# Nine instead of eight FFN slab pairs by the seven-product scheme, with two sums of weights per group made in DRAM and x read in by columns

### What is the reference?

```python
def first_block(x, p, norm_w, w_in, ...):
    h = x
    u = rmsnorm(h, norm_w)
    proj = jnp.einsum('bsd,dc->bsc', u, w_in)          # 2048 -> 8200 columns
    ...                                                # mLSTM, HGRN2, w_out, gate
def second_block(x, ...):
    ...
    merged = jax.nn.sigmoid(g_a) * (y_a @ w_up_a) + jax.nn.sigmoid(g_b) * (y_b @ w_up_b)
    x = x + merged @ w_o
    h = rmsnorm_2(x, ffn_norm_g)
    hid = h @ w_ffn_in                                 # 2048 -> 2 * 5632
    gate, up = hid[..., :5632], hid[..., 5632:]
    x = x + (jax.nn.silu(gate) * up) @ w_ffn_out       # 5632 -> 2048
    ple = p @ w_ple
    x = x + jax.nn.sigmoid(rmsnorm_2(x, ple_norm_g) @ w_ple_gate) * ple
```

### What does the change do?

Slab 6 of the FFN joins the groups (nine in the FFN, eleven in all), which leaves slabs 0 and 3 as standard, and every FFN group but the last has ten standard pieces. The sums for M5, like those for M7, are now made in DRAM (44 sums of 1 MB instead of 20, at places listed in SUM_AT), and r1 is loaded with the finished sum for M5; M1 reads its block through the ring of half pieces; only M4's sum is still accumulated into r1. The host hands over x also by columns, together with the norm's gain: x_stage is loaded in eight parts, each ahead of a weight piece, ScalarE and VectorE split it to hi and lo, and TensorE transposes nothing there. The first piece is loaded in two halves and its products are put in the order in which the operands come. The rows of x are loaded after the eighth piece, and their squares, the variance and the evacuation of the first slab come later. Some starts inside the first stage are shifted by one piece. The diff, cut to its core:

```diff
@@ -85,25 +86,27 @@
 MERGE_LAST = [("uA", 3), ("uB", 3)]
 MERGE_S = [1, 3]
 M_GROUPS = len(MERGE_S)
+MERGED_AT = (1, 4, 6)
 BLOCKS = [
     (1, [("gB", 0), ("uB", 0), ("gA", 2)]),
     (3, [("uA", 1), ("uB", 1), ("uA", 2), ("gB", 2), ("uB", 2)]),
-    (1, [("gate", 3), ("up", 3)]),
-    (2, [("gate", 6), ("out", (0, 1), 0)]),
-    (4, [("out", (0, 1), 2), ("up", 6)]),
-    (5, [("out", (3, 2), 0), ("out", (3, 2), 2, 0, 4)]),
-    (7, [("out", (3, 2), 2, 4, 8), ("out", (6, 4), 0)]),
-    (8, [("out", (6, 4), 2), ("out", (5, 7), 0, 0, 4)]),
-    (9, [("out", (5, 7), 0, 4, 8), ("out", (5, 7), 2)]),
+    (1, [("gate", 3), ("up", 3, 0, 0, 2)]),
+    (2, [("up", 3, 0, 2, 8), ("out", (0, 1), 0, 0, 4)]),
+    (4, [("out", (0, 1), 0, 4, 8), ("out", (0, 1), 2, 0, 6)]),
+    (5, [("out", (0, 1), 2, 6, 8), ("out", (3, 2), 0)]),
+    (6, [("out", (3, 2), 2), ("out", (4, 5), 0, 0, 2)]),
+    (7, [("out", (4, 5), 0, 2, 8), ("out", (4, 5), 2, 0, 4)]),
+    (8, [("out", (4, 5), 2, 4, 8), ("out", (6, 7), 0, 0, 6)]),
+    (9, [("out", (6, 7), 0, 6, 8), ("out", (6, 7), 2)]),
     (10, [("out", (8, 9), 0), ("out", (8, 9), 2)]),
 ]
-FILLS = [(0, 2, 0, 0, "d"), (0, 5, 0, 1, "d"), (1, 2, 1, 0, "d"), (1, 5, 1, 1, "d"), (2, 3, 3, 0, "d"), (2, 6, 3, 1, "d"),
-         (2, 8, 2, 0, "e"), (2, 11, 2, 1, "e"), (3, 11, 6, 0, "e"), (4, 1, 6, 1, "d"), (4, 3, 4, 0, "d"), (4, 6, 4, 1, "e"),
-         (5, 3, 5, 0, "d"), (5, 6, 5, 1, "e"), (5, 8, 7, 0, "e"), (5, 10, 7, 1, "e"), (6, 7, 8, 0, "e"), (6, 10, 8, 1, "e"),
-         (7, 1, 9, 0, "d"), (7, 1, 9, 1, "a"), (8, 1, 10, 0, "d"), (8, 2, 10, 1, "a")]
+FILLS = [(0, 2, 0, 0, "d"), (0, 4, 0, 1, "d"), (1, 2, 1, 0, "d"), (1, 4, 1, 1, "d"), (2, 7, 3, 0, "e"), (2, 9, 3, 1, "e"),
+         (3, 1, 2, 0, "d"), (3, 3, 2, 1, "d"), (4, 3, 4, 0, "d"), (4, 6, 4, 1, "e"), (4, 8, 5, 0, "e"), (5, 0, 5, 1, "d"),
+         (5, 9, 6, 0, "e"), (6, 1, 6, 1, "d"), (6, 3, 7, 0, "d"), (6, 6, 7, 1, "e"), (7, 6, 8, 0, "e"), (7, 8, 8, 1, "e"),
+         (8, 1, 9, 0, "d"), (8, 1, 9, 1, "a"), (9, 1, 10, 0, "d"), (9, 2, 10, 1, "a")]
 FILLS = [(c + M_GROUPS, *x) for c, *x in FILLS]
-HID_T = {0: 0, 1: 1, 2: 1, 3: 0, 4: 1, 5: 0, 6: 0, 7: 1, 8: 0, 9: 1, 10: 2}
-HID_S = [0, 1, 0, 1, 2, 0, 1, 2]
+HID_T = {0: 0, 1: 1, 2: 1, 3: 0, 4: 0, 5: 1, 6: 0, 7: 1, 8: 0, 9: 1, 10: 2}
+HID_S = [0, 1, 0, 2, 1, 0, 2, 1, 0]
 OUT_LAST = 10
 S_GROUPS = len(BLOCKS)
 S_ORDER = [(m, q) for m in ("M1", "M2", "M5") for q in range(4)] + [(m, q) for q in range(4) for m in ("M6", "M7", "M3")] \
@@ -111,8 +114,8 @@
 S_LEAD = 2
 
 
-SUM_FROM, SUM_STEP = 16, 9
-SUMS_BEFORE = {"hB0": 3, "hB1": 6, "hA": 10, "h1": 16, "f1": 20}
+SUMS_UPTO = {"hB0": 44, "hB1": 70, "hA": 101, "h1": 163, "f1": 198, "qk0": 205, "qk1": 213, "qk2": 221, "qk3": 229,
+             "s0": 253, "s1": 261, "ffn": 275}
 
 
 class Plan:
...
@@ -253,9 +256,9 @@
             for h in range(2):
                 free = {0: self.g_plan + 6, M_GROUPS: self.g_block}.get(c)
                 free = self.s_at[c - 1, "M4", 2 * h + 1] if free is None else free
-                self.loads.append((free, self.s_at[c, "M1", 2 * h], "r1", h, c))
+                self.loads.append((free, self.s_at[c, "M5", 2 * h], "r1", h, c))
             for i, (m, q) in enumerate(S_ORDER):
-                for what, first, last in (("b21", "M2", "M2"), ("b22", "M6", "M3"), ("sum", "M7", "M7")):
+                for what, first, last in (("b11", "M1", "M1"), ("b21", "M2", "M2"), ("b22", "M6", "M3"), ("seventh", "M7", "M7")):
                     if m == first:
                         slot = RAW // 2 + n % 4
                         need = at(i - S_LEAD if m == "M6" else i)
...
@@ -268,7 +271,7 @@
 
 def plan_aux():
 
-    names = [("xT", i) for i in range(8)]
+    names = []
 
     def two(name, *key):
         names.extend((name, *key, i) for i in range(2))
...
@@ -493,9 +503,9 @@
             slot = PLAN.slot[g] if g >= PLAN.g_plan else g % RAW
             return raw[:, slot]
 
-        S_SRC = {"M1": None, "M2": "b21", "M5": None, "M6": None, "M7": "sum", "M3": "b22", "M4": None}
+        S_SRC = {"M1": "b11", "M2": "b21", "M5": None, "M6": None, "M7": "seventh", "M3": "b22", "M4": None}
         S_ADDEND = {"M6": "b22"}
-        S_DMA = {"M5": ("b12", "M1"), "M4": ("b21", "M6")}
+        S_DMA = {"M4": ("b21", "M6")}
         S_SUMS = [x for x in S_ORDER if x[0] in S_ADDEND]
         S_BANK = {"M5": 1, "M3": 1, "M7": 2}
         S_FORM = {"M5": 0, "M6": 1, "M7": 2, "M3": 3}
@@ -519,21 +529,27 @@
 
         def r1_added(eng, c, m, q):
 
-            eng.wait_ge(sem(f"r1_added{q}"), 16 * (2 * c + (1 if m == "M5" else 2)))
+            eng.wait_ge(sem(f"r1_added{q}"), 16 * (c + 1))
 
         def s_weights(c, what, q):
 
-            if what == "sum":
-                return summed[2 * c + q // 2].rearrange("p (k c) -> p k c", c=COLS)[:, q % 2 * PK:q % 2 * PK + PK, :]
+            if what == "seventh":
+                return summed[4 * c + q // 2].rearrange("p (k c) -> p k c", c=COLS)[:, q % 2 * PK:q % 2 * PK + PK, :]
             k = (KD // 2 if what in ("b22", "b21") else 0) + q * PK
             w, col = s_columns(c, 0 if what in ("b11", "b21") else 1)
             return chunks(w, col, k, PK)
 
-        def sum_rows(i, k):
-
-            c, h = divmod(i, 2)
-            w, col = s_columns(c, 1)
-            return chunks(w, col, 4 * h + k * KD // 2, 4).rearrange("p k c -> p (k c)")
+        def sum_terms(i):
+
+            c, n = divmod(i, 4)
+            h = 4 * (n % 2)
+            (w, first), (_, second) = s_columns(c, 0), s_columns(c, 1)
+            x, y = ((second, h), (second, KD // 2 + h)) if n < 2 else ((first, h), (second, h))
+            return [chunks(w, col, k, 4).rearrange("p k c -> p (k c)") for col, k in (x, y)]
+
+        def summed_in_dram(eng, i):
+
+            eng.wait_ge(sem(f"summed{i % 4}"), 16 * (i // 4 + 1))
 
         def s_columns(c, half):
 
...
@@ -632,9 +648,21 @@
         def _(sp):
             piece = [0]
 
+            copied = [0]
+
+            def copies_for_sums(g):
+
+                while copied[0] < len(SUM_AT) and SUM_AT[copied[0]] <= g:
+                    i = copied[0]
+                    copied[0] += 1
+                    if i >= 4:
+                        summed_in_dram(sp, i - 4)
+                    sp.dma_start(summed[i], sum_terms(i)[0]).then_inc(sem(f"copied{i % 4}"), 16)
+
             def load(src, i=0):
 
                 g = piece[0]
+                copies_for_sums(g)
                 piece[0] += 2
 
                 sp.wait_ge(lo_ready, g - RAW + 2 + i * ROUND)
...
@@ -649,30 +677,17 @@
 
                 return A[w][:, q:q + 2].rearrange("p q k c -> p (q k) c")
 
-            def load_first(n):
-
-                for g in range(piece[0], piece[0] + n):
-                    sp.dma_start(raw[:, g], chunks("w_in", A_COLS[0], g * PK, PK))\
-                        .then_inc(first_loaded[g], 16)
-                piece[0] += n
-
-            def load_x(c):
-                sp.dma_start(resid[:, :, c * COLS:(c + 1) * COLS],
-                             A["x"][0].rearrange("(t p) c -> p t c", p=P)[:, :, c * COLS:(c + 1) * COLS])\
-                    .then_inc(sem(f"x_loaded{c}"), 16)
-
-
-            sp.dma_start(gains[:, C_NORM:C_NORM + KD], A["vectors"][:, C_NORM:C_NORM + KD]).then_inc(sem("norm_loaded"), 16)
-            for h in range(2):
-                sp.dma_start(resid[:, :, h * S:(h + 1) * S],
-                             A["x"][0].rearrange("(t p) c -> p t c", p=P)[:, :, h * S:(h + 1) * S])\
-                    .then_inc(sem(f"x_first{h}"), 16)
-            load_first(2)
-            load_x(1)
-            load_first(2)
-            load_x(2)
-            load_x(3)
-            load_first(4)
+            for g in range(RAW):
+                c0, c1 = (0 if g == 0 else KD + 2 * g * S), KD + (2 * g + 2) * S
+                sp.dma_start(x_stage[:, c0:c1], A["x_gain_and_columns"][:, c0:c1]).then_inc(sem(f"x_first{g}"), 16)
+                for c in range(PK if g == 0 else 1):
+                    n = 1 if g == 0 else PK
+                    sp.dma_start(raw[:, g, c:c + n], chunks("w_in", A_COLS[0], g * PK + c, n))\
+                        .then_inc(first_half_loaded if g == 0 and c == 0 else first_loaded[g], 16)
+            piece[0] += RAW
+            for t in range(T):
+                sp.dma_start(resid[:, t, :], A["x"][:, t, :]).then_inc(sem(f"x_loaded{t}"), 16)
+                load(chunks("w_in", A_COLS[1], 2 * t * PK, 2 * PK))
 
 
             sp.dma_start(gains[:, KD:C_END], A["vectors"][:, KD:C_END]).then_inc(sem("gains_loaded"), 16)
...
+            for c in A_COLS[2:]:
                 load_slab("w_in", c)
             for s in range(4):
 
-                copy_for_sum(14 + s)
                 load_slab("w_out", s * COLS, 4, KD // 2)
                 load_slab("w_out", s * COLS, 4)
-            for i in range(18, 2 * S_GROUPS):
-                copy_for_sum(i)
 
             sp.wait_ge(sem("h_added"), 1)
```

(154 more changed lines are left out.)

19 lines of the change are left out of this document (9 added, 10 removed).

### Where does the old version spend its time?

How to read it: one execution, slowest core, us unless ns; L and a number is a source line. 1 busy time by engine, 2 the same in 40 slices (tenths; PEclk the granted TensorE clock), 3 DMA queues, 4 the chain that set the end, 5 groups by cost and what they waited for, 6 DMA issues and landing times.

```text
span 2007.5 us, 23478 instructions
## 1 busy us (share of the span) xinstructions
PE 1994.3 (99%) x9210; PEld 1657.5 (83%) x9210; DVE 1433.0 (71%) x1529; ACT 1116.2 (56%) x1386; POOL 119.2 (6%) x144
## 2 busy tenths in 40 slices
PE   9999999999999999999999999999999999999999
PEld 7888888888888888888888888888888888888887
DVE  5877676655666666767777656877888888888764
ACT  6545454555466555556655445656556656666553
POOL 1000000000001100001000000110001001000000
PEclk9999999999999999999999999999999999999999
DMA  8767576877875554458877655788888888888553
GB/s 307 252 210 237 204 257 216 285 257 265 288 230 206 184 214 168 171 195 237 258 238 236 226 182 217 223 258 261 265 256 232 274 266 238 265 261 255 202 186 124
DMA packets 81230, 466.74 MB, mean 232 GB/s; under 512 B 9504, under 2 KB 10784, under 8 KB 40992
## 3 DMA queue, kind: packets, MB, share of 16 engines
q1 hardware_dynamic: 66720, 402.32, 53.9%
q0 software_dynamic: 14400, 62.92, 17.3%
HBM read 460.49 MB, written 46.66 MB: 253 GB/s over the span
## 4 chain that ended last, share of the span: by engine, by line
PE 89%; DMA 5%; DVE 4%; ACT 1%; issue 1%; SPq 0%; DVEq 0%; ACTq 0%
PE acc L1302 46%; PE acc L1307 23%; PE aux L1648 10%; PE aux L1652 5%; DVE wlo L2452 2%; PE aux L1285 2%; DMA raw<-in_w_ffn_in 2%; DMA ple<-in_w_ffn_in 1%; PE aux L1365 1%; DMA raw<-in_w_ffn_out 1%; DVE wlo L1800 1%; DVE ple L2447 1%; ACT whi L884 0%; PE aux L1729 0%; DMA raw<-in_w_in 0%
## 5 line engine op out<-in xcount | busy, mean ns | idle before, releaser
L1800 DVE TENSOR_TENSOR wlo<-raw,whi 128x1024 fp32r<-128x1024 f32 x544 | 662.7, 1223 | 408.0 <-ACT whi L884 398.3
L884 ACT ACTIVATE whi<-raw 128x1024 fp32r<-128x1024 f32 x544 | 573.6, 1059 | 645.6 <-PE acc L1307 554.9
L1302 PE MATMUL acc<-whi,actA_hi 128*128 128x512 f32 x960 | 380.7, 397 | 2.5 <-ACT whi L884 2.5
L1302 PE MATMUL acc<-whi,actA_lo 128*128 128x512 f32 x960 | 375.7, 391 | 0.0
L1302 PE MATMUL acc<-whi,actB_hi 128*128 128x512 f32 x860 | 337.6, 393 | 0.2 <-DVE actB_lo L2569 0.2
L1302 PE MATMUL acc<-whi,actB_lo 128*128 128x512 f32 x860 | 334.7, 389 | 0.0
L1307 PE MATMUL acc<-wlo,actA_hi 128*128 128x512 f32 x960 | 257.1, 390 | 0.0
L1307 PE MATMUL acc<-wlo,actB_hi 128*128 128x512 f32 x860 | 230.3, 390 | 0.7 <-DVE wlo L1800 0.6
L2452 DVE TENSOR_TENSOR wlo<-ple,whi 128x1024 fp32r<-128x1024 f32 x160 | 193.4, 1221 | 37.1 <-ACT whi L1124 33.7
L1124 ACT ACTIVATE whi<-ple 128x1024 fp32r<-128x1024 f32 x160 | 167.3, 1058 | 93.1 <-PE acc L1307 55.4
L1302 PEld LDWEIGHTS acc<-whi,actA_hi 128*128 128x128 f32 x960 | 181.3, 189 | 39.9 <-issue 3.2
(11 more groups left out here) (336 smaller groups left out, 2285.9 us busy)
## 6 DMA issues: line engine op xcount, KB each, us to landing
raw<-in_w_in SPq DMA_DIRECT2D x116, 1024.0 KB, 4.9
raw<-in_w_ffn_out SPq DMA_DIRECT2D x44, 1024.0 KB, 7.5
raw<-in_w_ffn_in SPq DMA_DIRECT2D x64, 512.0 KB, 7.6
ple<-in_w_ffn_in POOLq DMA_DIRECT2D x64, 512.0 KB, 9.5
raw<-in_w_ffn_in SPq DMA_DIRECT2D x24, 1024.0 KB, 6.9
raw<-summed SPq DMA_DIRECT2D x40, 512.0 KB, 8.2
summed<-in_w_ffn_in POOLq DMA_DIRECT2D x16, 1024.0 KB, 10.6
raw<-in_w_out SPq DMA_DIRECT2D x16, 1024.0 KB, 6.3
```

What stands on the lines that cost most here:

```text
L884: act.activation(whi[:, g % RING], raw_piece(g), ACT.Copy).then_inc(hi_ready, 1)
L1302: pe.matmul(acc2(n)[:, t, :], act[x][:, k + c, t * P:(t + 1) * P], whi[:, g % RING, c, :], start=(p == 0 and c == 0 and x == 0), stop=False)
L1800: dve.tensor_tensor(wlo[:, g % RING], raw_piece(g), whi[:, g % RING].bitcast(F32), ALU.subtract)\
```

### What were the times without the change?

| | |
|---|---|
| time, median of 3 runs | 2005.68 us (2004.9 to 2015.84) |
| the profiled execution | 2009.22 us |
| its span in the trace | 2007.5 us |
| PE busy | 1994.3 us (99%), 9210 matmuls and transposes |
| DVE, ACT, POOL busy | 1433.0 (71%), 1116.2 (56%), 119.2 us (6%) |
| granted TensorE clock, mean | 0.998 |
| split of a piece, DVE (wlo) and ACT (whi) | 1223 ns and 1059 ns each |
| DMA queue of SyncE | 402.32 MB, 53.9% of 16 engines |
| DMA queue of GpSimd | 62.92 MB, 17.3% |

### Faster or slower?

New time over old: 1.011, so slower.

| | before | changed |
|---|---|---|
| time, median of 9 runs each | 2006.17 us | 2027.87 us (2020.29 to 2034.9) |
| ratio of the times | | 1.011, 95% interval 1.0097 to 1.0123 |
| span of the profiled execution | 2007.5 us | 2032.7 us |
| PE busy | 1994.3 us, 9210 matmuls | 1994.2 us, 9146 matmuls |
| DMA, hardware and software queue | 402.32 and 62.92 MB | 452.66 and 69.21 MB |

The account below looks back on a forecast made before the run. The prediction took TensorE as the bound, busy 1994.3 of 2007.5 us. Its terms, 5.4 + 2.6 + 3.0 - 1.5 = 9.5 us saved, gave 1996 us, 8 times in 10 between 1990 and 2003 us.

Parts of the forecast that it names:

- 5.4 us for matmuls: FFN: one slab pair's 192 matmuls become 168; 24 fewer at 224 ns each save 5.4 us, all on the path.
- 2.6 us for transposes: Start: of eight groups of four transposes of x, 0.44 us each, the six behind the first matmuls save 2.6 us.
- 3.0 us for the earlier first product: Start: fewer bytes ahead of piece 0 bring the first product from 10.46 to near 7.5 us, a gain of 3 us.
- 1.5 us of new waits: First stage and FFN: 24 more sums of 1 MB and denser splits add 1.5 us of waits in all.
- 5.6 us at the start: Start of the kernel: 2.6 us from transposes gone plus 3.0 us from the earlier first product.
- DMA in the first stage: First stage: sums every 6 instead of 9 pieces raise the DMA share from 0.71 to about 0.85, still below full.
- The strongest way to the other side: Eleven groups: denser pieces make VectorE and DMA late, some 2 us each, and early sums delay first slabs: 2008 us.
- PE's idle 13.2 us: Whole kernel before: of TensorE's idle 13.2 us, 3.7 us lie outside the first 16 and last 48 us.

### Why was the prediction wrong?

The forecast was 1996 us, between 1990 and 2003 us; 2027.87 us were measured. The sum was 5.4 us for matmuls, 2.6 us for transposes and 3.0 us for the earlier first product, less 1.5 us of new waits. "FFN stage" below is the time from the first hidden slab to the last variance, read from one trace per kernel; "half piece" is one of the 512 KB loads that the products of a group read through four slots of the ring.

- **1.5 us of new waits: the step that failed.** The term was read from busy shares, VectorE "from 0.83 to about 0.86" and traffic per time level. Both shares in fact fell in the FFN (from 1290 to 1900 us VectorE was busy for 491 instead of 498 us, the DMA share was 0.79 instead of 0.82), and still the FFN stage took 693.0 us. With the copies taken out of the way of the loads (the queue freed) it took 687.7 us, where 664.6 - 5.4 = 659.2 us were to be had: about 28 us stood where 1.5 us were put. Where the loss was gone, VectorE was busy for 521 of 610 us, the 0.85 that was forecast. The share of an engine says nothing of how soon a buffer must come back.
- **5.4 us for 24 fewer matmuls: right in size, and hidden.** Where the new waits were taken out, the FFN stage took 658.0 to 658.9 us, against 664.6 us with x by columns and the groups of before: 5.7 to 6.6 us.
- **5.6 us at the start: right in mechanism, too large in what arrived.** With x by columns alone the time fell by 3.4 us (ratio 0.9988, 0.9979 to 0.9998), and nine traces with this start are 1.6 to 5.0 us ahead at ScalarE's first use of gate, with a median of 2.7 us. The first product came at 5.44 us, sooner than the 7.5 us of the forecast, and the second piece, whose weights landed at 9.14 us, still kept the 5.0 us of lead where 3.0 us were put. The missing transposes brought it to 7.2 us at the seventh piece. Then 1.8 to 3.4 us went to a wait that the sum didn't have: PE waits for the evacuation of the first slab, which comes later since the squares of x do. That the 5.0 us of the changed kernel's own trace come near to 5.6 us is luck.
- **DMA in the first stage: right.** The share went from 0.71 to 0.80 (0.85 was forecast), and from 100 to 200 us, where the sums are made, PE was busy for 99.80 us before and after.
- **The strongest way to the other side** named late VectorE and DMA in each of eleven dense groups at 2 us each, 2008 us. Its sum doesn't come out: 11 x 2 us on top of 2005.68 - 11.0 us are about 2017 us, before any delay of the first slabs. The direction was this one, late loads were named rightly, and the price was too low still: the FFN alone lost about 28 us in nine groups, some 3 us each. VectorE was not the cause.
- **Not in the sum at all:** the queue of SyncE stopped behind a copy whose accumulation had not landed. With the copies no longer triggered by the loads of x the kernel took 2023.47 instead of 2027.87 us, so this cost about 4.4 us.
- **A reading of no weight:** of PE's idle 13.2 us before, 4.2 and not 3.7 us lie outside the first 16 and the last 48 us.

The main cause: a dense group (28 pieces of the seven-product scheme with ten standard pieces between them) asks for its half pieces faster than four slots can be refilled, because each load is in flight for 6.4 us and more; the block for the product M6 comes too late, and with it all that is split behind it. Five runs bear on it. Nine groups with the old sums and x by columns took 2031.83 us, against 2003.61 us with the eight groups of before: the density carries the whole loss. The other four start from the changed kernel with the queue freed, 2023.47 us. With M7's four half pieces sent to DRAM, so that they occupy no slot but move the same bytes, it took 1994.06 us, at a higher DMA share (0.81 against 0.78); without these loads it took 1994.63 us. With M4's accumulating transfer sent to DRAM and its wait cut it took 2020.76 us, so neither that wait nor the 9.3 us of that transfer in the chain is the cause. Without that transfer it took 1994.99 us, as half pieces then landed after 4.8 us: a shorter flight helps as much as a free slot.

The loss is where flight time and number of loads meet. As an estimate, take the half pieces of a group times their median flight (issue to landing), divided by four slots, and set it against the time of the group's matmuls at 224 ns each (64.5 us for the 288 of a dense group, 75.3 us for the 336 of the mean group before):

| kernel | half pieces x flight / 4 | share of the group | time |
|---|---|---|---|
| x by columns, groups of before | 24.1 us | 0.32 | 2003.61 us |
| the same with the new sums | 24.9 us | 0.33 | 2007.29 us |
| nine groups, old sums (12 half pieces, 8.5 us) | 25.4 us | 0.39 | 2031.83 us |
| nine groups, new sums, queue freed (16, 6.4 us) | 25.7 us | 0.40 | 2023.47 us |
| M4's transfer sent to DRAM (16, 6.7 us) | 26.9 us | 0.42 | 2020.76 us |
| M7's loads sent to DRAM (12, 6.7 us) | 20.1 us | 0.31 | 1994.06 us |
| no transfer for M4 (16, 4.8 us) | 19.2 us | 0.30 | 1994.99 us |
| no loads for M7 (12, 5.4 us) | 16.2 us | 0.25 | 1994.63 us |

The full loss stands at shares of 0.39 and more and not at 0.33 and less; nothing between was run, and within the three slow kernels the share doesn't order the times. 12 half pieces don't save a group whose loads fly 8.5 us, and 16 don't hurt one whose loads fly 4.8 us.

In this light the new sums in DRAM did two things. At the old density they cost 3.7 us (2007.29 against 2003.61 us, by the times alone not clear of noise), with four more loads through the slots. At the new density they helped by 8 us (2023.47 with the queue freed, against 2031.83 us), as they take four accumulations per group away. That the helping part is the shorter flight of the other loads is argued from the landing times (8.5 us with two accumulations per quarter, 6.4 us with one), and was not isolated: ScalarE's waits for the accumulations themselves were longer too (40.6 us with two per quarter, 27.2 us with one).

What stays open: all weights are loaded by one queue that runs in order, and it stood waiting for a buffer to come free for about 530 of the 610 us from 1290 to 1900 us, in the slow kernel with the queue freed as in the fast one with M7's loads sent to DRAM. How much of a half piece's lateness came from the load ahead of it in the queue was not separated. The four kernels with M7's or M4's transfers left out or sent elsewhere compute other numbers for M7 or M4, so they are measures and no kernels to keep. A fifth slot, a likely cure by this account, was not tried, nor were ten standard pieces placed otherwise among the 28.

### What carries over to other kernels?

When a plan packs the same loads into less time, count for each buffer the time from its release to its next use and set it against the landing time of a load; the busy share of the engines can fall while this margin breaks. Ask of each new transfer what buffer it holds and what other transfers it slows, not only how many bytes it adds. And in a queue that runs in order, any wait put ahead of the loads stops all of them: here one copy cost about 4.4 us.

The Trainium skill has a reading for this picture ("Perfetto Trace Analysis", "Optimization Strategy"): the same gap repeating on the engine that should be full can mean too little room for the next tile, the number of buffers among the reasons. The changed kernel's trace agrees, with 22.8 us of waits in 20 places on PE from 1290 to 1900 us at a DMA share of 0.79.

### What did the runs show of the hardware?

- An accumulating transfer that nobody waits for still slows the loads beside it. Half pieces of 512 KB landed after 4.8 us (median) with no accumulation in the FFN, after 6.4 us with four per group, and after 6.6 us where nobody waited for those four and they added in DRAM. Bytes alone don't say it: taking as many bytes of plain loads away gave 5.4 us.
- A transfer of 512 KB from DRAM to DRAM (7.3 us to landing) in place of one from DRAM to the chip's own memory cost no time, though it slowed its neighbours: that kernel ran at 1994.06 us, as the one without the transfer (1994.63 us), while half pieces landed after 6.7 instead of 5.4 us.
- After PE had stood idle for want of the first piece of w_o, the first 12 matmuls took 3.75 + 1.51 us instead of 1.81 + 0.91 us. The granted clock was 0.57 of full speed from 1134 to 1140 us, most of that at the lower level of 1.2 GHz, and 1.00 from 1140 us on. So a gap of 3.9 us cost about 2.5 us more behind it.
